# Down projection of a diffusion block in five chunks of k tiles, two of them by Strassen's seven products

**Profile.** One profiled execution on the slowest core, in us unless ns is written; L12 is line 12 of the kernel. 1 busy time (PEld: TensorE's weight loads), 2 busy tenths in 40 slices (PEclk: granted clock), 3 DMA queues, 4 the chain that ended last, 5 costly groups with the idle time before them and its releaser, 6 DMA issues.

```text
span 2813.4 us, 37119 instructions
## 1 busy us (share of the span) xinstructions
PE 2770.0 (98%) x14856; PEld 2307.7 (82%) x14856; DVE 2020.2 (72%) x2664; ACT 1060.5 (38%) x1560; POOL 359.8 (13%) x529
## 2 busy tenths in 40 slices
PE   7999999999999999999999999999999999999998
PEld 2688888888888888888888888888888888888887
DVE  6546776987774776667789999999999984343345
ACT  4332333223443532222255555555555552222221
POOL 0001331001343000011000111111111110000000
PEclk9999999999999999999999999999999999999999
DMA  9736884336675536666634444444443345434333
GB/s 403 313 94 150 196 188 138 122 120 201 218 232 188 207 129 202 227 233 238 226 128 154 146 153 142 148 142 150 151 145 123 120 144 171 139 98 137 97 96 122
DMA packets 140879, 473.50 MB, mean 168 GB/s; under 512 B 24625, under 2 KB 24881, under 8 KB 135842
## 3 DMA queue, kind: packets, MB, share of 16 engines
q1 hardware_dynamic: 83778, 301.92, 33.2%
q0 software_dynamic: 48480, 156.09, 17.4%
q10 hardware_dynamic: 8448, 13.11, 1.3%
HBM read 426.53 MB, written 44.43 MB: 167 GB/s over the span
## 4 chain that ended last, share of the span: by engine, by line
PE 91%; DMA 3%; DVE 3%; ACT 2%; issue 1%; ACTq 0%; DVEq 0%; SPq 0%
PE ps L2598 19%; PE ps L2287 12%; PE ps L2289 12%; PE ps L2288 11%; PE ps L2599 10%; PE ps L2627 6%; PE ps L2628 6%; PE ps L2629 6%; PE ps L2304 2%; DMA kf<-kf_st 1%; PE ps L2255 1%; PE ps L2331 1%; PE ps L2373 1%; PE ps L2305 1%; PE ps L2256 1%; DMA hw_raw<-in_w_in 1%
## 5 line engine op out<-in xcount | busy, mean ns | idle before, releaser
L1242 DVE TENSOR_TENSOR hw_lo<-hw_raw,hw_hi 128x1024 fp32r<-128x1024 f32 (+1 forms) x348 | 384.5, 1105 | 601.7 <-ACT hw_hi L754 600.0
L754 ACT ACTIVATE hw_hi<-hw_raw 128x1024 fp32r<-128x1024 f32 (+1 forms) x348 | 333.7, 961 | 1032.5 <-DMA hw_raw<-in_w_in 453.6
L2598 PE MATMUL ps<-t_hi_lo,wx_hi 128*128 128x512 f32 x1312 | 464.0, 396 | 0.0
L1952 DVE TENSOR_TENSOR wx_lo<-wx,wx_hi 128x1024 fp32r<-128x1024 f32 x287 | 350.9, 1223 | 44.3 <-ACT wx_hi L1142 39.6
L2599 PE MATMUL ps<-t_hi_lo,wx_lo 128*128 128x256 f32 x1312 | 365.5, 279 | 0.0
L2287 PE MATMUL ps<-h_hi,hw_hi 128*128 128x512 f32 x896 | 354.0, 395 | 0.0
L2598 PE MATMUL ps<-h_hi_lo,wx_hi 128*128 128x512 f32 x984 | 349.6, 396 | 0.0
L2289 PE MATMUL ps<-h_hi,hw_lo 128*128 128x512 f32 x896 | 349.4, 390 | 0.0
L2288 PE MATMUL ps<-h_lo,hw_hi 128*128 128x512 f32 x896 | 348.7, 389 | 0.0
L1142 ACT ACTIVATE wx_hi<-wx 128x1024 fp32r<-128x1024 f32 x287 | 302.7, 1055 | 105.8 <-PE ps L2599 99.9
L2598 PEld LDWEIGHTS ps<-t_hi_lo,wx_hi 128*128 128x128 f32 x1312 | 246.2, 188 | 59.0
(11 more groups left out here) (406 smaller groups left out, 4744.9 us busy)
## 6 DMA issues: line engine op xcount, KB each, us to landing
wx<-in_w_fi SPq DMA_DIRECT2D x164, 512.0 KB, 3.6
hw_raw<-in_w_in SPq DMA_DIRECT2D x128, 512.0 KB, 4.5
ada1m<-in_w_ar POOLq DMA_DIRECT2D x96, 512.0 KB, 4.4
ada_mix<-in_w_ac SPq DMA_DIRECT2D x16, 2048.0 KB, 14.5
hw_raw<-in_w_fo SPq DMA_DIRECT2D x64, 384.0 KB, 3.1
hw_raw<-in_w_fo SPq DMA_DIRECT2D x64, 320.0 KB, 2.8
ada1g<-in_w_ar POOLq DMA_DIRECT2D x32, 512.0 KB, 5.3
hw_raw<-in_w_glu SPq DMA_DIRECT2D x32, 512.0 KB, 4.6
```

The source lines that it names most:

```text
L754: act.activation(hw_hi[slot(n)][:, 0:width(n)], hw_raw[slot(n)][:, 0:width(n)], ACT.Copy).then_inc(w_hi, 1)
L1242: tt(hw_lo[s][:, 0:w], hw_raw[s][:, 0:w], hw_hi[s][:, 0:w].bitcast(F32), SUB).then_inc(w_lo, 1)
L1952: tt(wx_lo[b][:, :], wx[b][:, :], wx_hi[o % 4][:, :].bitcast(F32), SUB).then_inc(w_lo, 1)
L2598: mm(out[:, :], wh[:, c], both[:, :, k, :], start=opens and k == 0, stop=False, skip_group_check=True)
```

**Old kernel.**

- median of 3 runs: 2814.39 us (2812.7 to 2815.61)
- profiled execution: its time, its span: 2815.16 us, 2813.4 us
- PE busy: 2770.0 us, 98% of the span
- PEld (weight loads, overlapping PE) busy: 2307.7 us, 82%
- DVE busy: 2020.2 us, 72%
- ACT busy: 1060.5 us, 38%
- mean granted TensorE clock: 0.996
- PE's share of the chain that ended last: 91%

**Task.**

```python
D_MODEL, SEQ = 2048, 512
D_FF = -(-8 * D_MODEL // (3 * 256)) * 256      # 5632

def swiglu(h, w_in, w_out):
    a, b = jnp.split(h @ w_in, 2, axis=-1)
    return (jax.nn.silu(a) * b) @ w_out

x = x + gate_ffn[:, None] * swiglu(modulate(x, norm_ffn[l], shift_ffn, scale_ffn),
                                   w_ffn_in[l], w_ffn_out[l])
return rms_norm(x, norm_f)
```

**Patch.** The 44 k tiles are taken in chunks of 7, 12, 7, 12 and 6. The chunks of 7 and 6 are plain as before. In a chunk of 12, a pair of output tiles, two halves of 6 k tiles and two halves of 256 tokens make the blocks of Strassen's scheme: seven products of 6 k tiles, each of 18 matmuls of 256 columns. Four combined weight blocks for each pair of output tiles, and four combined activation blocks for each chunk, are formed on VectorE. Results that are shared between output blocks stay in PSUM, where the next product is accumulated on them ("chained"); between products ScalarE copies a bank's state out, multiplied by the gate, and VectorE adds the copies to `xout`. Weights have 12 buffers of 6 k tiles. The first four activation tiles are fetched and split during the last pair of the up projection. The last two m tiles are in halves as before, now over 6 k tiles.

```diff
+CHUNKS = ((0, 7, False), (7, 12, True), (19, 7, False), (26, 12, True), (38, 6, False))
+K_S = 6
+DOWN = [(c, x, i) for c, (k0, nk, blocked) in enumerate(CHUNKS) for x in range(KT // 2 if blocked else KT)
+        for i in range(7 if blocked else 2 if nk > K_S else 1)]
+N_FFN = N_D + len(DOWN) + 2
+D_FIRST = [DOWN.index((c, 0, 0)) for c in range(len(CHUNKS))] + [len(DOWN)]
+N_XC, N_FD = 4, 3 * KT - 2
+D_FREE = (280, 280, 280, 282, 282, 284, 284, 284, 285, 286, 287, 287)
...
+    dw_at = (36, 39, 0, 42, 45, 3, 6, 9, 12, 15, 18, 21)
+    dw = [at(f"dw{j}", o, [P, K_S * P]) for j, o in enumerate(dw_at)]
+    dw_lo = [at(f"dw_lo{j}", o, [P, K_S * P], F32R) for j, o in enumerate(dw_at)]
+    dw_hi = [at(f"dw_hi{j}", 24 + 3 * j, [P, K_S * P], F32R) for j in range(4)]
+    a_raw, a_lo = at("act_raw", 94, [P, 7, SEQ]), at("act_lo", 94, [P, 7, SEQ], F32R)
+    a_hi = at("act_hi", 61.75, [P, 7, SEQ], F32R)
+    b_at = (75.75, 108, 120, 132, 144, 156, 87.75)
+    b_raw = [at(f"blk_raw{j}", o, [P, K_S, CW]) for j, o in enumerate(b_at)]
+    b_both = [at(f"blk_lo_hi{j}", o, [P, 2, K_S, CW], F32R)[:, :] for j, o in enumerate(b_at[:6])] + [
+        at("blk_lo_hi6", 87.75, [P, 20, K_S, CW], F32R)[:, 0:20:19]]
+    b_lo, b_hi = [b[:, 0] for b in b_both], [b[:, 1] for b in b_both]
+    d_sum, v_sum = [at(f"down_sums{j}", pow_at + 2 * j, [P, 2, CW]) for j in range(2)]
+    d_five = at("down_five", 59.5, [P, CW])
+    xout = at("xout", 169.75, [P, 2, KT, CW])
...
+    def d_free(n):
+
+        a = D_FILL.index(DOWN[n])
+        return N_D + DOWN.index(D_FILL[a - 12]) + 1 if a >= 12 else N_W + D_FREE[a]
+
+    def d_hi_free(n):
+
+        return N_D + n - 3 if n >= 4 else N_W + 280
...
+    def d_banks(x):
+
+        return (ps[2], ps[4]) if x % 2 else (ps[0], ps[1])
+
+    def d_bank(m):
+
+        return ps[(3, 7, 5, 6)[m % 4]]
...
+                if g == TILES - 2:
+                    stored(7)
+                    pool.wait_ge(w_used, N_D - 6)
+                    load_act(0, 0)
...
+            def down_copy(c, x, i):
+
+                s = d_pair(c, x)
+                a, b = d_banks(x)
+                src, dst, row = ((a[:, 0:CW], d_sum[:, 0, :], 0), (b[:, CW:], d_five[:, :], 1), (a[:, 0:CW], d_sum[:, 1, :], 0),
+                                 None, (a[:, 0:CW], v_sum[:, 1, :], 1), None, (a[:, 0:CW], v_sum[:, 0, :], 1))[i]
+                act.wait_ge(w_used, N_D + D_FIRST[c] + 7 * x + i + 1)
+                if s == 0 and i == 0:
+                    act_stored(TILES - 1)
+                if s and i < 2:
+                    act.wait_ge(wz_free, wz_count(s - 1) + (2, 1)[i])
+                if s and i == 4:
+                    act.wait_ge(wz_free, wz_count(s))
+                m = 5 * KT + 2 * x + row
+                act.activation(dst, src, ACT.Copy, scale=mod_x[:, m:m + 1]).then_inc(fa_free, 1)
...
+            def block_sum(c, e):
+
+                if e == 0:
+                    dve.wait_ge(act_in[0], (64, 112)[c // 2])
+                if e == 1:
+                    dve.wait_ge(act_in[1], (48, 80)[c // 2])
+                if e == 2:
+                    dve.wait_ge(x_sum, d_sums(c, 0) - 4 + 1)
+                if e == 3:
+                    dve.wait_ge(act_in[2], (32, 48)[c // 2])
+                    dve.wait_ge(x_sum, d_sums(c, 0) - 4 + 3)
+                dst, a, b = ((4, 3, 0), (3, 6, 3), (5, 6, 4), (2, 1, 5))[e]
+                tt(b_raw[dst][:, :, :], b_raw[a][:, :, :], b_raw[b][:, :, :], SUB).then_inc(x_sum, 1)
...
+            def down_lo(n):
+
+                b, w = d_buffer(n), d_width(n)
+                dve.wait_ge(w_hi, N_D + n + 1)
+                tt(dw_lo[b][:, 0:w], dw[b][:, 0:w], dw_hi[n % 4][:, 0:w].bitcast(F32), SUB).then_inc(w_lo, 1)
...
+                if e == 0:
+                    landed(2)
+                    landed(3)
+                    dve.wait_ge(w_used, d_free(k[4]))
+                    tt(w[4], w[3], w[2], ADD).then_inc(x_sum, 1)
+                if e == 1:
+                    landed(0)
+                    dve.wait_ge(x_sum, s0 + 1)
+                    tt(w[3], w[0], w[3], SUB).then_inc(x_sum, 1)
+                if e == 2:
+                    dve.wait_ge(w_used, d_free(k[5]))
+                    tt(w[5], w[4], w[0], SUB).then_inc(x_sum, 1)
+                if e == 3:
+                    landed(1)
+                    dve.wait_ge(w_used, d_free(k[6]))
+                    dve.wait_ge(x_sum, s0 + 3)
+                    tt(w[6], w[1], w[5], SUB).then_inc(x_sum, 1)
...
+            def added_five(c, x):
+
+                s, out = d_pair(c, x), xout[:, 1, 2 * x + 1, :]
+                dve.wait_ge(fa_free, fa_count(s) + 2)
+                dve.wait_ge(fd_free, KT * (c // 2) + 2 * x + 2)
+                tt(out, out, d_five[:, :], ADD).then_inc(wz_free, 1)
+
+            def added_row(c, x):
+
+                s, out = d_pair(c, x), xout[:, :, 2 * x, :]
+                dve.wait_ge(fa_free, fa_count(s) + 3)
+                tt(out, out, d_sum[:, :, :], ADD).then_inc(wz_free, 1)
+
+            def added_bank(c, x):
+
+                s, out, m = d_pair(c, x), xout[:, :, 2 * x, :], 5 * KT + 2 * x
+                dve.wait_ge(w_used, N_D + D_FIRST[c] + 7 * x + 6)
+                dve.wait_ge(wz_free, wz_count(s) + 2)
+                stt(out, d_banks(x)[1][:, :].rearrange("p (h t) -> p h t", h=2), mod_x[:, m:m + 1], out, MUL, ADD).then_inc(wz_free, 1)
+
+            def added_low(c, x):
+
+                s, out = d_pair(c, x), xout[:, :, 2 * x + 1, :]
+                dve.wait_ge(fa_free, fa_count(s) + 5)
+                dve.wait_ge(wz_free, wz_count(s) + 1)
+                tt(out, out, v_sum[:, :, :], ADD).then_inc(wz_free, 1)
...
+                    if p == N_PAIR - 1:
+                        for k in range(4):
+                            act_lo(0, k)
...
+            for n, (c, x, i) in enumerate(DOWN):
+                if n + 2 < len(DOWN):
+                    down_lo(n + 2)
+                if CHUNKS[c][2]:
+                    if c and x == 0 and i == 0:
+                        down(c - 1, KT - 1)
+                    if x + 1 < KT // 2 and 2 <= i <= 5:
+                        down_weight_sum(c, x + 1, i - 2)
+                    if i == 1 and x:
+                        added_low(c, x - 1)
+                    if i == 3:
+                        added_five(c, x)
+                    if i == 6:
+                        added_row(c, x)
+                        added_bank(c, x)
+                    if i == 0 and 1 <= x <= CHUNKS[c + 1][1]:
+                        act_lo(c + 1, x - 1)
+                    continue
+                if c and x == 0 and i == 0:
+                    added_low(c - 1, KT // 2 - 1)
+                    if c == N_XC:
+                        dve.wait_ge(wz_free, wz_count(KT))
+                        link(dve.memset(ct[0][:, :], 0.0))
+                if i == 0 and 0 < x and (c < N_XC or x < KT - 1):
+                    down(c, x - 1)
+                if c < N_XC:
+                    e = n - D_FIRST[c] - 11
+                    if 0 <= e < 4:
+                        block_sum(c + 1, e)
+                    if 4 <= e < 11:
+                        block_lo(c + 1, e - 4)
+                    if 0 <= n - D_FIRST[c] - 27 < 4:
+                        down_weight_sum(c + 1, 0, n - D_FIRST[c] - 27)
...
-            pe.wait_ge(wz_free, 2 * N_PAIR - 2)
-            for q in range(4):
-                for m in range(KT if q < 3 else KT - 2):
-                    n, out = N_D + 2 * KT * q + 2 * m, ps[m % 4][:, :]
-                    if KT * q + m >= 4:
-                        pe.wait_ge(fd_free, KT * q + m - 3)
-                    for i, k in enumerate(range(QTILES) if n > N_D else ACT_ORDER):
-                        h, kk = k // 6, k % 6
-                        c, wh, wl = slice(P * kk, P * kk + P), hw_hi[slot(n + h)], hw_lo[slot(n + h)]
-                        if k == 0 or k == 6 or n == N_D and k == 8:
-                            pe.wait_ge(w_lo, n + h + 1)
-                        if m == 0:
-                            pe.wait_ge(fl_rd, QTILES * q + i + 1)
-                        mm(out, wh[:, c], act_view(a_hi, q, k), start=i == 0, stop=False)
-                        mm(out, wh[:, c], act_view(a_lo, q, k), start=False, stop=False)
-                        ins = mm(out, wl[:, c], act_view(a_hi, q, k), start=False, stop=i == QTILES - 1)
-                        if k == 5 or i == QTILES - 1:
-                            ins.then_inc(w_used, 1)
+            def down_plain(n):
+
+                c, m, i = DOWN[n]
+                out, nk, wh, wl = d_bank(m), CHUNKS[c][1], dw_hi[n % 4], dw_lo[d_buffer(n)]
+                if i == 0 and m < 4 and c:
+                    pe.wait_ge(fd_free, KT * (c // 2))
+                if i == 0 and m >= 4:
+                    pe.wait_ge(fd_free, KT * (c // 2) + m - 3)
+                if i == 0 and m == 2 and c == 0:
+                    pe.wait_ge(wz_free, 2 * N_PAIR)
```

(174 more changed lines are left out.)

111 lines of the change are left out of this document (59 added, 52 removed).

**Forecast.** The prediction took TensorE to bound the down projection, by the distance between matmul starts. It summed 2814.4 - 19.7 (matmuls) - 3 (early activations) + 1 (short waits) + 2 (tail) = 2794.7 us, predicting 2795 us, range 2786 to 2804 us.

**Effect.** New time over old: 0.9961, so close to no change.

The changed kernel takes 2806.26 us, the kernel before 2815.61 us (medians of five runs each): faster by 0.4%, ratio 0.9961 with a 95% interval of 0.995 to 0.9973. One of the five executions of the changed kernel took 10667.4 us at a granted clock of 0.521; the ratio leaves it out, and the median of the other four is 2805.18 us. The forecast was 2795 us, 2786 to 2804 us: the sign is right, but the gain is about half of what was forecast, and the time lies above the range.

A forecast was written before the change was run, and what follows sets the result against it.

The forecast's parts named there:

- Narrow matmuls at 0.120 us, so seven products pay little (19.7 us): Down projection: 256-column matmuls cost 53% of 512-column ones; Strassen's seven products cut 479.7 us to 460.0 us, removing 19.7 us.
- VectorE keeps up in the Strassen chunks, 14.0 of 15.1 us for each pair: Strassen chunks: VectorE's splits, sums and additions take 14.0 us per output-tile pair against TensorE's 15.1 us, 7% to spare.
- Weights are split two products ahead, so only short waits of TensorE, 1 us in all: Strassen chunks and block splits in the plain chunks: only short waits expected, adding 1 us.
- 3 us for the early fetch and split of the first activations: Before the first down matmul: early fetch and split removes most of TensorE's 4.0 us standstill, counted as 3 us.
- 2 us given back at the tail: Last tiles: second half shrinks from 66 to 36 matmuls, 3.6 us less cover for the norm; 2 us returns as wait.
- The way to a slower kernel, VectorE as the bound of the Strassen chunks, 2817 us: Strassen chunks: VectorE waits add 2 us per pair, 16 x 1.5 us stalls, worse tail, 2817 us; chance of slower 0.03.
- the 2814.4 us that the sum started from: Whole kernel before the change: the time of 2814.4 us from which the forecast's gains and losses were counted.

**Why the prediction was half right.**

**The main cause of the measured outcome.** Between the two profiled executions the stage saves 19.7 us of matmul time and 6.6 us at its start. It gives 12.6 us back in two waits of TensorE and the half-rate stretches behind them, 2.7 us in the tail and 0.8 us behind the load of the residual. That leaves some 10 us, about what the medians show. The two waits come from a weight load that is issued late: VectorE stands for it in front of a split that TensorE needs. With that load on counters of its own, so that it starts 8.8 us earlier in the stage while all work keeps its order, the kernel took 2794.45 us, against 2805.01 us for the changed kernel on the same chip and 2815.6 us for the kernel before. With only VectorE's order changed, the weight sums behind the last plain split, it took 2798.71 us. With the load started 4.7 us later instead, it took 2815.48 us, no gain at all.

- **Narrow matmuls at 0.120 us, so seven products pay little (19.7 us): right.** The trace after has them 0.120 us apart through both Strassen chunks and no wait of TensorE in either. The Trainium skill, page "TensorE: Matmul & The Clock Gate", section "Back-to-back issue gap", gives N / 2.4 + 2.5 ns for an isolated matmul, by which an estimate is 109 ns for 256 columns and 216 ns for 512. The traces show 120 and 227 ns; by the page's two figures the scheme would save 11% of a chunk's matmul time, by the measured ones it saves 7% (seven eighths of twice 0.120 over 0.2267), and the measurement decides.
- **VectorE keeps up in the Strassen chunks, 14.0 of 15.1 us for each pair: right, and too careful.** It was busy 99.56 of 122 us, 82% and not 93%. About half of the difference is overlap of the recorded durations, which add up to 106.5 us: a sum recorded with 0.95 us has its successor starting 0.87 us later (2394.33 and 2395.20 us).
- **Weights are split two products ahead, so only short waits of TensorE, 1 us in all: wrong, and this is the step that failed.** The waits and what follows them cost 10.6 us of kernel time by the run with the early loads. The step compared VectorE's work with TensorE's time and did not ask when the data of each operation could arrive. The four sums for the first pair of a Strassen chunk stand in VectorE's order ahead of plain splits that TensorE needs. Their weights share a load counter with the plain weights, and so the load is issued only when the last plain weights have been split. VectorE stood for 10.4 us (9.5 us in the trace of a second execution), TensorE for 3.8 us (2.9 us), twice. The Trainium skill, page "Trainium Architecture — The Big Picture", section "Inside one NeuronCore", states that each engine runs an instruction stream of its own and that they are synchronized through semaphores alone. By that rule a wait holds all that stands behind it on its engine, related or not, and the trace agrees: the split behind the sum had its input at 2383.9 us and ran at 2393.07 us.
- **The half rate behind a wait: not in the sum.** After gaps of 4.22 us between starts the clock fell to 1.2 GHz, and 1.7 and 2.9 us more went in matmuls at 0.43 us. That is over a third of the 12.6 us. The Trainium skill, "TensorE: Matmul & The Clock Gate", section "What's actually happening", names 1.2 GHz for an array that has been idle and 2.4 GHz for one kept busy, and the trace agrees. The kernel before already had it: twelve matmuls from 2316.83 us on took 5.3 us instead of 2.7 us, and I had counted the gap there but not this.
- **3 us for the early fetch and split of the first activations: too small, and credited to the wrong part.** The gap and its half-rate stretch were worth 4.1 + 2.5 us. What removed them is that the change puts the split of the first weights ahead of the activation splits. With the early loads and the activation splits put back alone, the trace has no gap and the stage is 1.4 us longer (454.2 against 452.8 us up to the last tiles). With the weight splits put back too, it has a gap of 3.65 us again and is 457.4 us long. The early fetch stayed in both kernels; whether a late one would matter is not shown. One activation split of 0.62 us feeds three matmuls of 0.68 us, so activations can be split on the way, and only the weight must be there first.
- **2 us given back at the tail: about right.** The wait of TensorE before its very last squares grew from 1.0 to 2.7 us, and one of 0.4 us before the reciprocal root of the first half is new. VectorE scales eight output tiles of the first half (3.2 us) before it adds the last tile of the second, and TensorE now has fewer matmuls to cover that. From the first narrow matmul to the end of the span it was 30.2 us before and 25.7 us after: 4.5 us less, where 7.2 - 2 = 5.2 us were forecast, so 2.7 us came back.
- **The way to a slower kernel, VectorE as the bound of the Strassen chunks, 2817 us: not taken.** TensorE has no wait in them.

The forecast of 2795 us is close to the 2794.45 us of the kernel with early loads. That is in part luck and no proof of the sum. The start of the stage gained 3.6 us more than was counted. Against that the kernel before was 1.2 us slower than the 2814.4 us that the sum started from, and the tail gave back 0.7 us more; the other 1.5 us are less than executions differ by ahead of the stage. What this kernel does show is that the saving of matmul time is real once the waits are gone: from the last up matmul to the last tiles it needs 452.8 us, against 451.4 us of matmuls alone.

**What to carry to other kernels.**

A check of capacity, an engine's busy time against the time it has, doesn't find this kind of loss. At each change from one kind of work to another, follow the first operation of the new kind back to its load and ask what the load waits for, and then see what stands behind that operation on its engine. In this kernel a counter shared by two kinds of loads tied the first load of the new kind to the last use of the old one. Price a stall of TensorE with the stretch at half rate that may follow it: here that added 1.7 and 2.9 us to two waits of 3.8 us.

**What the runs showed of the hardware.**

- Starts of 256-column fp32r matmuls are 0.120 us apart, those of 512 columns 0.2267 us: half the columns for 53% of the time, over some 900 matmuls of 512 columns and 2000 of 256 in the trace of the changed kernel.
- Each gap between starts of 3.2 to 8.5 us in or just before the down projection was followed by matmuls at 0.43 us, after some of them at once, after others 0.8 to 1.6 us behind the restart (1.6 us for a gap of 3.3 us). After gaps of up to 2.4 us there were none. A longer gap did not mean more slow matmuls: 10 distances of 0.41 us and more followed a gap of 8.5 us, 7 and 13 the two gaps of 4.22 us.
- Four loads of 384 KB issued 0.4 to 0.5 us apart landed 3.1, 4.0, 5.3 and 5.8 us after their issue; the median of all such loads is 3.1 us.
- Two executions of the changed kernel reached the stage in question 4.2 us apart (2317.3 and 2313.1 us). A difference of a few microseconds is better read from the start of the stage than from the span.
